# Feed-forward of a two-layer encoder: one product of 512 columns in place of two of 256, in four of seven block products of two chunks a layer

**Profiler page.** How to read it: one execution, slowest core, us unless ns; L and a number is a source line. 1 busy time by engine, 2 the same in 40 slices (tenths; PEclk the granted TensorE clock), 3 DMA queues, 4 the chain that set the end, 5 groups by cost and what they waited for, 6 DMA issues and landing times.

```text
span 1037.3 us, 15366 instructions
## 1 busy us (share of the span) xinstructions
PE 1028.6 (99%) x6088; PEld 903.3 (87%) x6088; DVE 842.0 (81%) x1173; ACT 599.2 (58%) x837; POOL 105.1 (10%) x160
## 2 busy tenths in 40 slices
PE   9999999999999999999999999999999999999997
PEld 7888888988998998998888888889888988988985
DVE  4497788699899689688997667797899798698697
ACT  6221356565584574575775555656664774674675
POOL 0347101000000000001013000000000000000003
PEclk9999999999999999999999999999999999999999
DMA  8798979226745645633998733166056547447423
GB/s 325 141 397 288 292 204 251 84 50 224 205 131 163 186 130 172 175 99 97 372 263 238 212 106 111 43 213 253 1 127 208 163 133 202 149 134 202 148 51 112
DMA packets 37110, 182.97 MB, mean 176 GB/s; under 512 B 5808, under 2 KB 5936, under 8 KB 22960
## 3 DMA queue, kind: packets, MB, share of 16 engines
q1 hardware_dynamic: 23184, 108.57, 29.8%
q0 software_dynamic: 13568, 72.91, 28.4%
q10 hardware_dynamic: 288, 0.52, 0.2%
HBM read 137.20 MB, written 27.33 MB: 159 GB/s over the span
## 4 chain that ended last, share of the span: by engine, by line
PE 95%; DVE 3%; DMA 1%; ACT 1%; issue 0%; POOL 0%; POOLq 0%; ACTq 0%; DVEq 0%
PE bank L769 30%; PE bank L770 30%; PE bank L771 30%; PE bank L974 2%; PE bank L952 1%; PE bank L937 1%; DVE w_l L1508 1%; DMA raw<-weights 1%; PE bank L792 1%; DVE big L1947 0%; PE bank L996 0%; DVE hx L1953 0%; DVE a_l L1721 0%; ACT big L1167 0%; ACT big L1144 0%
## 5 line engine op out<-in xcount | busy, mean ns | idle before, releaser
L1116 ACT ACTIVATE w_h<-big 128x1024 fp32r<-128x1024 f32 x210 | 221.7, 1058 | 216.2 <-PE bank L771 215.5
L769 PE MATMUL bank<-a_h,w_h 128*128 128x256 f32 (+1 forms) x892 | 294.4, 330 | 0.3 <-DVE w_l L1508 0.3
L771 PE MATMUL bank<-a_h,w_l 128*128 128x256 f32 (+1 forms) x892 | 292.8, 328 | 0.0
L770 PE MATMUL bank<-a_l,w_h 128*128 128x256 f32 (+1 forms) x892 | 292.8, 328 | 0.0
L1508 DVE TENSOR_TENSOR w_l<-big,w_h 128x1024 fp32r<-128x1024 f32 x210 | 252.1, 1227 | 21.8 <-ACT w_h L1116 21.8
L769 PE MATMUL bank<-w_h,hx 128*128 128x512 f32 x568 | 221.8, 391 | 0.0
L770 PE MATMUL bank<-w_l,hx 128*128 128x512 f32 x568 | 221.1, 389 | 0.0
L771 PE MATMUL bank<-w_h,hx 128*128 128x512 f32 x568 | 221.0, 389 | 0.0
L769 PEld LDWEIGHTS bank<-a_h,w_h 128*128 128x128 f32 x892 | 169.6, 190 | 16.0 <-issue 0.5
L771 PEld LDWEIGHTS bank<-a_h,w_l 128*128 128x128 f32 x892 | 169.6, 190 | 15.0
L770 PEld LDWEIGHTS bank<-a_l,w_h 128*128 128x128 f32 x892 | 169.6, 190 | 14.4
(11 more groups left out here) (189 smaller groups left out, 1243.3 us busy)
## 6 DMA issues: line engine op xcount, KB each, us to landing
big<-blocks SPq DMA_DIRECT2D x56, 1024.0 KB, 5.0
big<-big POOLq DMA_DIRECT2D x30, 1024.0 KB, 7.7
raw<-weights SPq DMA_DIRECT2D x52, 512.0 KB, 8.5
raw<-t_sums SPq DMA_DIRECT2D x16, 512.0 KB, 3.6
t_sums<-sevens POOLq DMA_DIRECT2D x6, 1024.0 KB, 13.7
t_sums<-t_sums POOLq DMA_DIRECT2D x6, 1024.0 KB, 12.5
raw<-sevens SPq DMA_DIRECT2D x12, 512.0 KB, 7.0
bias_tiles<-big POOLq DMA_DIRECT2D x8, 632.0 KB, 9.8
```

The lines of the kernel that those rows point to most:

```text
L769: nc.tensor.matmul(dst, sh, mh, start=start, stop=False, skip_group_check=again)
L770: nc.tensor.matmul(dst, sh, ml, start=False, stop=False, skip_group_check=again)
L771: return nc.tensor.matmul(dst, sl, mh, start=False, stop=stop, skip_group_check=again)
L1116: nc.scalar.activation(wh_all[:, w % SLOTS, :], src, ACT.Copy).then_inc(w_hi, 1)
```

**Old kernel.**

| What | Value |
|---|---|
| Median of 3 runs | 1040.02 us (1039.74 to 1040.84) |
| The profiled execution: its own time, its span | 1039.44 us, 1037.3 us |
| Granted TensorE clock, mean | 0.998 of full speed |
| TensorE matmul busy | 1028.6 us, 99% |
| Weight load busy | 903.3 us, 87% |
| VectorE busy | 842.0 us, 81% |
| ScalarE busy | 599.2 us, 58% |
| Chain that ended last | TensorE 95%, VectorE 3%, DMA 1%, ScalarE 1% |
| Up matrix of chunk 2, first layer, 339.3 to 379.6 us | TensorE 40.30, VectorE 28.76, ScalarE 25.75 us busy |
| Down matrix of that chunk, 379.6 to 417.7 us | TensorE 38.10, VectorE 35.33, ScalarE 21.36 us busy |

**Task.**

```python
def sqrelu_mlp(h, w_up, w_down):
    a = jax.nn.relu(h @ w_up)
    return (a * a) @ w_down

# in each of the two layers, behind the mixer (convolution, then attention):
h = rmsnorm(x, norm_mlp[i])
x = x + sqrelu_mlp(h, mlp_w_up[i], mlp_w_down[i])
```

**Patch.** In chunks 2 and 3 of each layer, the up products P1, P6, P7 and P4 issue two matmuls in place of three. The rounded weights meet the rounded input and its rest side by side in one matmul of 512 columns, and the low weights meet the rounded input in one of 256. The result of one quarter then fills a whole bank: its first half holds two of the three parts, its second half the third. These products take banks 4 to 7. The halves are added later: ScalarE copies the second half, and VectorE adds the first half to it (`both_parts`); for P7 there are two additions in `c_add`. The fourth product P4, which went from PSUM straight into ReLU, now takes a copy and an addition first. As banks 4 and 5 are needed, the P2 product of the down matrices of chunks 1 and 2 is added to the result at once (`P2_OUT`), where it built up over the layer before. The high and low input become two halves of one tensor. The diff, without the counting of semaphores:

```diff
+WIDE = (2, 3)
+P2_OUT = tuple(1 + CHUNKS * _n + _c for _n in range(2) for _c in (1, 2, 3))
-STARTS = (0, 1, CHUNKS + 1)
+STARTS = (0, 1, 3, 4, CHUNKS + 1, CHUNKS + 3, CHUNKS + 4)
...
-        a_h = sb("a_h", [P, KT, SEQ], f32r)
-        a_l = sb("a_l", [P, KT, SEQ], f32r)
+        a_both = sb("a_both", [P, 2, KT, SEQ], f32r)
+        a_h, a_l = a_both[:, 0], a_both[:, 1]
...
+        def u_both(name, k):
+            if name in IN_A:
+                k0, t = IN_A[name]
+                return a_both[:, :, k0 + k, t:t + 256]
+            return sum_room[name].rearrange("p (l k t) -> p l k t", l=2, k=4)[:, :, k, :]
...
+        wide_bank = [banks[:, 512 * b:512 * b + 512].rearrange("p (l t) -> p l t", l=2) for b in range(4, 8)]
+        wide_half = [banks[:, 2048:4096].rearrange("p (o l t) -> p o l t", o=4, l=2)[:, :, low, :] for low in range(2)]
...
             (TensorE, second)
+                    if name == "P2" and tc not in BY_UNIT and (tc - 1) % CHUNKS in WIDE:
+                        pe.wait_ge(up_both, 3 * wide_index(*divmod(tc - 1, CHUNKS)) + 3)
...
             (TensorE, up_seven)
+                    if name == "P1" and wide:
+                        pe.wait_ge(adds, adds_after(CHUNKS * n + c, "P2"))
...
+                    if name == "P6" and wide:
+                        pe.wait_ge(up_both, 3 * wide_index(n, c) + 1)
...
+                    if name == "P7" and wide:
+                        pe.wait_ge(up_both, 3 * wide_index(n, c) + 2)
...
+                                if wide and name in ("P1", "P6", "P7", "P4"):
+                                    nc.tensor.matmul(wide_bank[o], wh[:, a, f], u_both(name, k), start=fresh and k == 0,
+                                                     stop=False, skip_group_check=True)
+                                    last = nc.tensor.matmul(wide_bank[o][:, 0, :], wl[:, a, f], mh[:, k, :], start=False,
+                                                            stop=k == 3, skip_group_check=True)
+                                    continue
                                 last = three(dst[:, o, :], wh[:, a, f], wl[:, a, f], mh[:, k, :], ml[:, k, :],
                                              fresh and k == 0 and o % 2 == 0, k == 3, True)
...
             (ScalarE, up_seven)
-                        nc.scalar.activation(X_BLOCK["X22"], up_pair("P1"), ACT.Copy).then_inc(up_copy, 1)
+                        nc.scalar.activation(X_BLOCK["X22"], wide_half[1] if wide else up_pair("P1"), ACT.Copy).then_inc(up_copy, 1)
...
                     else:
-                        relu_square(tb, 3, up_pair("P4"), X_BLOCK["X12"])
+                        if wide:
+                            nc.scalar.activation(X_BLOCK["X12"], wide_half[1], ACT.Copy).then_inc(up_copy, 1)
+                            act.wait_ge(up_both, 3 * wide_index(n, c) + 3)
+                        relu_square(tb, 3, X_BLOCK["X12"] if wide else up_pair("P4"), X_BLOCK["X12"])
                         x_block(tc, "P6")
...
             (VectorE)
+            def both_parts(n, c, i):
+                dst, copied = (("X22", 1), ("X21", 2), ("X12", 4))[i]
+                dve.wait_ge(up_copy, copies_before(n, c) + copied)
+                nc.vector.tensor_tensor(X_BLOCK[dst], wide_half[0], X_BLOCK[dst], ALU.add).then_inc(up_both, 1)
...
+                elif name == "P7":
+                    dve.wait_ge(up_copy, copies_before(n, c) + 3)
+                    link(nc.vector.tensor_tensor(X_BLOCK[dst], wide_half[1], X_BLOCK[dst], ALU.add))
+                    nc.vector.tensor_tensor(X_BLOCK[dst], wide_half[0], X_BLOCK[dst], ALU.add).then_inc(c_sum, 1)
+                    return
...
                 for pos in range(7):
                     lo(first + 2 * pos + 3)
+                    if c in WIDE and pos in (1, 3):
+                        both_parts(n, c, pos // 2)
...
                     lo(first + 2 * pos + 4)
...
+                if c in WIDE:
+                    both_parts(n, c, 2)
...
             (VectorE, evict)
-                if name == "P2" and tc not in ENDS:
+                if name == "P2" and tc not in ENDS and tc not in P2_OUT:
                     return
```

More of the change, by code:

```diff
@@ L184, in by_block, with adds_of @@
     return [t for t in range(N_SECOND) if t not in BY_UNIT].index(tc)
+def adds_of(tc):
+    return 16 if tc in ENDS else 14 if tc in P2_OUT else 12
 def adds_before(tc):
[L189 to L194, removed]
+    return sum(adds_of(t) for t in range(tc)) + (18 if tc > CHUNKS else 0)
+ADDS_WO = sum(adds_of(t) for t in range(CHUNKS + 1))
 SQ_PER = (6, 6, 6, 6)
@@ L203, in adds_after, with wide_index, copies_before @@
     done = order[:order.index(name) + 1]
-    n = sum(2 for p in done if p != "P2" or tc in ENDS) + (2 if tc in ENDS and "P7" in done else 0)
+    n = sum(2 for p in done if p != "P2" or tc in ENDS or tc in P2_OUT) + (2 if tc in ENDS and "P7" in done else 0)
     return adds_before(tc) + n
+def wide_index(n, c):
+    return len(WIDE) * n + WIDE.index(c)
+def copies_before(n, c):
+    return sum(4 if t % 3 + 1 in WIDE else 3 for t in range(3 * n + c - 1))
 def first_bank(tc, name):
@@ L468, in encoder @@
         up_copy = sem("up_copy")
+        up_both = sem("up_both")
         c_sum = sem("c_sum")
@@ L860, in up_seven @@
                 first, order, _ = MATRIX[q]
+                wide = c in WIDE
+                copied = copies_before(n, c)
                 for pos, name in enumerate(order):
+                    if name == "P1" and wide:
+                        pe.wait_ge(adds, adds_after(CHUNKS * n + c, "P2"))
                     if name == "P1":
@@ L870, in up_seven @@
                         pe.wait_ge(in_lo, 4 * n + IN_ORDER.index(name) + 1)
[L871 to L874, removed]
+                    if name == "P6" and wide:
+                        pe.wait_ge(up_both, 3 * wide_index(n, c) + 1)
+                    elif name == "P6":
+                        pe.wait_ge(up_copy, copied + 1)
+                    if name == "P7" and wide:
+                        pe.wait_ge(up_both, 3 * wide_index(n, c) + 2)
+                    elif name == "P7":
+                        pe.wait_ge(up_copy, copied + 2)
                     if name == "P3":
-                        pe.wait_ge(up_copy, 3 * tb + 3)
+                        pe.wait_ge(up_copy, copied + 3)
                     if name == "P4":
@@ L1215, in up_seven @@
                     elif pos == 2:
-                        nc.scalar.activation(X_BLOCK["X21"], up_pair("P6"), ACT.Copy).then_inc(up_copy, 1)
+                        nc.scalar.activation(X_BLOCK["X21"], wide_half[1] if wide else up_pair("P6"), ACT.Copy).then_inc(up_copy, 1)
                     elif pos == 3:
@@ L1590, in in_rest, with c_add @@
                                         u_part(IN_ORDER[i], False).bitcast(f32), ALU.subtract).then_inc(in_lo, 1)
-            def c_add(tb, i):
-                dst, name, copied = (("X22", "P2", 1), ("X11", "P7", 3), ("X21", "P3", 2))[i]
-                dve.wait_ge(up_copy, 3 * tb + copied)
+            def both_parts(n, c, i):
+                dst, copied = (("X22", 1), ("X21", 2), ("X12", 4))[i]
+                dve.wait_ge(up_copy, copies_before(n, c) + copied)
+                nc.vector.tensor_tensor(X_BLOCK[dst], wide_half[0], X_BLOCK[dst], ALU.add).then_inc(up_both, 1)
+            def c_add(n, c, i):
+                dst, name, copied = (("X22", "P2", 1), ("X11", "P7", 3), ("X21", "P3", 2))[i]
+                if c not in WIDE:
+                    dve.wait_ge(up_copy, copies_before(n, c) + copied)
+                elif name == "P7":
+                    dve.wait_ge(up_copy, copies_before(n, c) + 3)
+                    link(nc.vector.tensor_tensor(X_BLOCK[dst], wide_half[1], X_BLOCK[dst], ALU.add))
+                    nc.vector.tensor_tensor(X_BLOCK[dst], wide_half[0], X_BLOCK[dst], ALU.add).then_inc(c_sum, 1)
+                    return
+                else:
+                    dve.wait_ge(up_both, 3 * wide_index(n, c) + copied)
                 nc.vector.tensor_tensor(X_BLOCK[dst], up_pair(name), X_BLOCK[dst], ALU.add).then_inc(c_sum, 1)
@@ L1640, in up_seven @@
                         dve.wait_ge(unit_done, first + 2 * pos + 2)
-                        c_add(tb, {1: 0, 4: 1, 5: 2}[pos])
+                        c_add(n, c, {1: 0, 4: 1, 5: 2}[pos])
                     if pos == 3:
```

**Estimate beforehand.** The prediction took TensorE to bound the feed-forward, busy without gaps. From 1040.0 us it took 3.3 for the merge and added 13.2 for stalls: 1049.9, shaded to 1049.5 us, range 1044 to 1053.

**Outcome.** Change in run time: +1.4%.

The kernel became slower: 1054.72 us (1054.47 to 1056.1), where the kernel before took 1039.88 us in the same comparison. The ratio is 1.0145, with a 95% interval of 1.0133 to 1.0157. The profiled execution has a span of 1052.2 us, 14.9 us more than before.

What follows compares the result with a forecast made beforehand.

Steps and rivals of the forecast that it cites:

- two stalls of TensorE that were forecast: Down matrix of each wide chunk: waits for the third unit's weights and a later weight part, 3.3 us together, 13.2 in all.
- its gain from the merge: Up matrices of the wide chunks: 256 pairs of 256-column matmuls merged, 0.0129 us saved each, 3.3 us in all.
- The doubled P7 addition: Before the down product: shifts VectorE's work by 1.14 us; third unit's low weights ready at 385.5, stall about 0.7 us.
- The P4 chain: Addition, ReLU, square, rounding after the fourth up product: weight part ends near 393.5 us, TensorE wants it at 390.2.
- The sum itself: Whole kernel: 1040.0 less 3.3 for the merge plus 13.2 for stalls gives 1049.9 us, shaded to 1049.5.
- The early additions and the extra P2 evictions: VectorE in wide chunks: early additions of about 1.14 us and added P2 evictions fit into its idle time.
- The strongest way to the other side: Whole kernel: VectorE and ScalarE keep up, only the 3.3 us show, 1036.7 us; chance of faster by over 0.2%: 0.10.

**Why the prediction was right in direction and wrong in size.**

The forecast was 1049.5 us, between 1044 and 1053. Measured were 1054.72 us, so the direction was right and the time lies above the range. The two stalls of TensorE that were forecast came at their places and for their reasons. What failed is the sum: it ended with these two stalls, and 5.2 us more came behind them, 3.2 us of it at half clock; and its gain from the merge, 3.3 us, was 2.2 us.

The main cause of the slowdown is that the last up product of each wide chunk, P4, no longer goes from PSUM straight into ReLU. It first needs a ScalarE copy and a VectorE addition that stands behind other work in VectorE's queue. ReLU waits 2.76 us for it, the input of the down matrix's third product comes late, and VectorE, which must finish that input before it makes the next low weight part, begins this part 4.1 us later. It was 1.6 us ahead of TensorE before, so TensorE now stands still. With ReLU reading PSUM directly the kernel took 1040.77 us, 13.95 us less. (The two were measured in two comparisons, in which the kernel before took 1039.88 and 1040.29 us, so the difference holds to about 0.4 us.) With ReLU reading PSUM directly and the addition still made, but unused, it took 1043.96 us: 10.8 us come with ReLU's wait for the addition (with the ScalarE copy and the half clock), and 3.2 us with VectorE's time for it.

Point by point:

- **The merge saves 0.0129 us for each of 256 pairs, 3.3 us.** Too much, by 1.1 us. A merged matmul of 512 columns and one of 256 take 0.353 us, in three of the four products, where the paces of the kernel before say 0.3465 us; only P7 came near that, 5.56 us for its 16 pairs. An up matrix gained 0.54 us and four of them 2.2 us. In a kernel with neither the P4 addition nor the second P7 addition, undoing the merge alone cost 1.9 us (1037.84 to 1039.74 us). The sizes were taken from streams in which all matmuls have one width; why the mixed stream is slower stays open. The first pair of a product, and the first matmul of the next product, in the kernel after:

```profile
339.49 0.39 PE L927 MATMUL bank<-a_both,w_h 128*128 128x512 f32 x1
339.71 0.28 PE L929 MATMUL bank<-a_both,w_l 128*128 128x256 f32 x1
...
345.13 0.28 PE L795 MATMUL bank<-a_both,w_h 128*128 128x256 f32 x1
```

From 339.49 to 345.13 is one product of 16 pairs, 5.64 us, or 0.3525 a pair.

- **The doubled P7 addition delays the third unit's weights and stalls TensorE 0.7 us a chunk.** Right: 0.61 to 0.62 us. (The two times that the forecast sets against each other, 385.5 and 384.97, give 0.5; 0.7 comes out with the 0.2 us ahead of its unit that it asks of a weight part one step later.) With a single addition in place of two, on top of ReLU reading PSUM directly, these waits went, and 2.9 us in all (1040.77 to 1037.84 us).

- **The P4 chain stalls TensorE until its fourth low weight part is made, near 393.5 us; with the first wait 3.3 us a chunk, 13.2 in all.** The mechanism was right and the time close. TensorE resumed at 393.17 us. Its fifth unit could have begun at 379.26 + 4 x 2.72 = 390.14 us, so 3.0 us were lost where 3.3 were forecast, the slower first matmul behind the first wait included. The waits alone were 11.6 us in all, 1.6 us less than forecast. ScalarE's weight rounding stayed behind the waiting ReLU and came 4.7 us later (389.41 for 384.70). The Trainium skill says in "TensorE: Matmul & The Clock Gate", section "Architectural detail: the array is 16× 32×32, not 1× 128×128", that ScalarE and VectorE take their instructions strictly in order; the trace agrees, with these 4.7 us.

- **The sum itself: 1040.0 - 3.3 + 13.2 = 1049.9 us, shaded to 1049.5.** This is the step that failed. It has no term for what follows a stall, and puts it at nothing without a reason. Against 1049.9 us the merge brought 1.1 us less and the waits cost 1.6 us less, but behind the waits came 5.2 us more; the 0.4 us of shading, for which no reason was given, went the wrong way too. Two stretches at a granted clock of 0.50 cost 1.6 us each, 3.2 us. The eight first matmuls cost 0.08 us more each, 0.6 us. VectorE, one to two steps late, made TensorE wait at three further units of layer 1, 0.9 us in all with their slower first matmuls. The last 0.5 us were not placed. By an estimate from these figures, with the clock at full speed the time would have been about 1051.5 us (1054.72 - 3.2), or up to 0.9 us more if the late steps had then shown in layer 2 as in layer 1: inside the range. The clock is at 1.00 in these stretches in the kernel before, and the forecast says nothing of it; yet both falls followed the longer of the two waits that it foresaw. In the kernel whose ReLU reads PSUM directly, and which has no such wait, the clock stayed at 1.00 there. The Trainium skill, in the same page, section "HAM oscillation — how this bites in real kernels", tells of a matmul kernel whose waits for transfers bring TensorE back to the half clock; here the waits are for VectorE, and the trace agrees for two of four, with 0.50 granted, and not for the other two.

- **The early additions and the extra P2 evictions fit into VectorE's idle time.** Right, as far as a cost would show. With ReLU reading PSUM directly and one P7 addition all of them are still there, and the kernel took 1037.84 us, 2.4 us less than before.

- **The strongest way to the other side: both engines keep up, 1036.7 us.** It did not happen: the weight part was 1.6 us ahead of TensorE and came 4.1 us later. With the two late steps taken out the kernel took 1037.84 us. It leaves a part of the sums out, so it is no way to have the gain.

What stays open: why the half clock came in layer 2 and not in layer 1, after waits of the same length. The 10.8 us between an addition that ReLU waits for and the same addition unused include the ScalarE copy, which no run separates.

**What to carry to other kernels.**

When a matmul saves time by leaving its result in two pieces, ask who puts them together, and where in that engine's queue. The additions for the early products fell into idle time, and no cost of theirs showed. The second P7 addition cost 2.9 us. The last one fed ReLU and the next stage at once and cost 14 us, for a gain of 2 from the whole change. And when TensorE is forecast to stand still, add what comes behind: here a time at half clock, and the later steps of an engine that has fallen behind.

**What the runs showed of the hardware.**

- A wait of TensorE of 2.1 to 2.2 us, by the profile's count, was followed by about 3.4 us at a granted clock of 0.50, in two cases of four. The fall came 1.2 us (934.9) and 0.6 us (1016.9) after work had begun again, and not in the wait.
- A 512-column matmul followed by one of 256 takes 0.353 us for the pair in three of the four products, 0.006 us more than their paces in streams of one width (0.2267 and 0.1198 us) add up to. In P7 it takes 0.3475 us (5.56 us for 16 pairs), 0.001 us more.
- The first 512-column matmul after a wait has its successor 0.31 us behind it, in place of 0.227, at full clock.
